# Mixture-of-experts stage: tokens sorted into five slots by router group, with moving weights, in place of every expert on every token

**Trace summary.** One profiled execution on the slowest core, in us unless ns is written; L12 is line 12 of the kernel. 1 busy time (PEld: TensorE's weight loads), 2 busy tenths in 40 slices (PEclk: granted clock), 3 DMA queues, 4 the chain that ended last, 5 costly groups with the idle time before them and its releaser, 6 DMA issues.

```text
span 1240.4 us, 19509 instructions
## 1 busy us (share of the span) xinstructions
PE 1187.7 (96%) x7992; PEld 1057.1 (85%) x7992; DVE 641.2 (52%) x721; ACT 464.5 (37%) x533; POOL 157.2 (13%) x90
## 2 busy tenths in 40 slices
PE   8997999999999999996999999999999989999998
PEld 8985579999999989965498999999989865899997
DVE  2226566565555554056566655555564843655653
ACT  3423323333333333432333333333343864443431
POOL 2433000000000003616000000000046420000000
PEclk9997999999999999997999999999999999999999
DMA  9702634554444338107254554445414035355431
GB/s 314 195 2 87 252 103 171 203 203 193 162 161 194 135 105 237 67 1 235 113 192 183 203 198 164 158 190 203 169 35 170 1 136 203 136 203 195 170 141 68
DMA packets 78562, 193.94 MB, mean 156 GB/s; under 512 B 17648, under 2 KB 48544, under 8 KB 74032
## 3 DMA queue, kind: packets, MB, share of 16 engines
q1 hardware_dynamic: 76368, 184.23, 40.8%
q10 hardware_dynamic: 640, 6.27, 1.3%
q0 software_dynamic: 1504, 2.73, 0.9%
HBM read 192.14 MB, written 1.08 MB: 156 GB/s over the span
## 4 chain that ended last, share of the span: by engine, by line
PE 80%; DVE 7%; issue 6%; ACT 3%; DMA 2%; POOL 1%; DVEq 0%; POOLq 0%; ACTq 0%
PE bank L990 73%; PE bank L1031 2%; DMA WB<-gates_scratch 1%; DVE LNB L1791 1%; PE bank L1083 1%; DVE WA L1517 1%; DMA gates_scratch<-WB 1%; DVE AC L1749 1%; PE bank L1065 1%; POOL QL L547 1%; PE bank L1044 0%; ACT WH L654 0%; PE bank L1190 0%; PE bank L1059 0%; PE bank L1069 0%
## 5 line engine op out<-in xcount | busy, mean ns | idle before, releaser
L990 PE MATMUL bank<-XTH,WH 128*128 128x256 f32 x1280 | 362.8, 283 | 1.3 <-DVE XTL L1734 0.8
L990 PE MATMUL bank<-XTH,WL 128*128 128x256 f32 x1280 | 362.2, 283 | 0.0
L990 PE MATMUL bank<-XTL,WH 128*128 128x256 f32 x1280 | 362.2, 283 | 0.0
L990 PEld LDWEIGHTS bank<-XTH,WH 128*128 128x128 f32 x1280 | 245.5, 192 | 3.5 <-issue 1.0
L990 PEld LDWEIGHTS bank<-XTL,WH 128*128 128x128 f32 x1280 | 245.5, 192 | 1.6
L990 PEld LDWEIGHTS bank<-XTH,WL 128*128 128x128 f32 x1280 | 245.5, 192 | 0.0
L1539 DVE TENSOR_TENSOR WL<-WE,WH 128x2048 fp32r<-128x2048 f32 x80 | 183.1, 2291 | 38.3 <-ACT WH L654 36.3
L654 ACT CAST WH<-WE 128x2048 fp32r<-128x2048 f32 x80 | 151.9, 1903 | 105.7 <-PE bank L990 95.3
L1543 DVE TENSOR_TENSOR WL<-WE,WH 128x2048 fp32r<-128x2048 f32 x48 | 109.9, 2290 | 85.4 <-ACT WH L658 85.4
L990 PE MATMUL bank<-WH,HIDH 128*128 128x512 f32 x384 | 150.3, 391 | 3.1 <-DVE HIDL L1535 1.8
L658 ACT CAST WH<-WE 128x2048 fp32r<-128x2048 f32 x48 | 91.5, 1906 | 158.1 <-PE bank L990 149.2
(11 more groups left out here) (288 smaller groups left out, 1626.6 us busy)
## 6 DMA issues: line engine op xcount, KB each, us to landing
WE<-in_exp_w_gate_up SPq DMA_DIRECT2D x32, 2048.0 KB, 9.0
WE<-in_exp_w_down SPq DMA_DIRECT2D x32, 1024.0 KB, 4.9
WE<-in_w_up SPq DMA_DIRECT2D x16, 1024.0 KB, 5.2
WE<-in_w_down SPq DMA_DIRECT2D x16, 1024.0 KB, 5.6
WE<-in_w_in SPq DMA_DIRECT2D x7, 2048.0 KB, 9.4
WE<-in_w_in SPq DMA_DIRECT2D x8, 1024.0 KB, 8.7
WB<-in_w_out SPq DMA_DIRECT2D x2, 2560.0 KB, 10.5
WB<-gates_scratch ACTq DMA_DIRECT2D x2, 2048.0 KB, 8.6
```

The lines of the kernel that those rows point to most:

```text
L990: ins = nc.tensor.matmul(dst, lhsT, rhs, start=first and n == 0, stop=last and n == len(pairs) - 1)
```

**Timings so far.**

| | before |
|---|---|
| median of 3 runs | 1242.46 us (1239.92 to 1244.7) |
| the profiled execution's own time | 1242.1 us |
| its span, first to last instruction | 1240.4 us |
| mean granted TensorE clock | 0.986 of full |
| PE busy, DVE busy, ACT busy, POOL busy | 96%, 52%, 37%, 13% of the span |
| moved by DMA | 193.94 MB, 156 GB/s over the span |

**Computes.**

```python
grp_score = jnp.sum(lax.top_k(grp, TOP_K)[0], -1)          # grp: 4 groups of 4 experts
sel_group = jnp.argmax(grp_score, -1)
in_group = jnp.repeat(jax.nn.one_hot(sel_group, N_GROUPS) > 0, EXPERTS_PER_GROUP, axis=-1)
_, top_idx = lax.top_k(jnp.where(in_group, biased, -jnp.inf), TOP_K)
sel = jnp.take_along_axis(scores, top_idx, -1)
weights = sel / jnp.sum(sel, -1, keepdims=True)
gates = jnp.sum(jax.nn.one_hot(top_idx, N_EXPERTS, dtype=jnp.float32) * weights[..., None], 1)
h = jnp.einsum('td,edf->tef', t, w_gate_up)                # 16 experts, 1024 -> 2 x 256
a = jax.nn.silu(h[..., :D_EXPERT]) * h[..., D_EXPERT:] * gates[..., None].astype(h.dtype)
y = jnp.einsum('tef,efd->td', a, w_down)                   # 256 -> 1024
```

**Modification.** Each token is put into one of five slots of 128 tokens. Slots 0 to 3 hold the first 128 tokens of groups 0 to 3, and slot 4 the tokens above 128 of the one group that has more. A slot is run through the four experts of its group alone, so a layer has N_UNIT = 20 units (slot, expert) of 128 tokens each.

- **Sorting.** DVE's choice of the group (gsel) goes to the PE, which counts each token's rank in its group ("rank", five float32 products of four columns). DVE turns ranks into places and compares them with a table of 1 to 128 ("place"), which gives a one-hot matrix SEL of 2 tiles of 128 tokens by 640 places. The PE multiplies the token rows (split into X1H and X1L by ACT and DVE, in place of the split of the transposed tokens) by SEL: for slots 0 to 3 eight jobs g0 to g7 of four matmuls with 512 columns, for slot 4 32 matmuls with 128 columns. It transposes SEL (10 tiles) and gathers the gates ("sgate", 10 float32 matmuls of four columns). ACT and DVE split the gathered tokens into XS. keep_warm(26) and keep_warm(10) stand before rank and gather.
- **Units.** The tokens are stationary and the weights move: 8 chunks times three matmuls with 512 columns make gate and up of a unit together. Silu on ACT (128x256), one instruction on DVE for the product with up and the gate, two transposes on the PE, a split of 128x256 on ACT and DVE, and 12 matmuls with 512 columns for down, which accumulate over the slot's four experts in banks sy0 and sy1. When a slot is done ACT and DVE split its output (`slot_high`, `slot_low`) into the place of its tokens.
- **Return.** `scatter` multiplies the transposed SEL by the slots' outputs: 8 matmuls with 512 columns for each of y0 to y3 for slots 0 to 3, and 2 for slot 4.
- **Weights** are loaded in blocks of 1 MB: A and B (the first and the second four chunk rows of gate and up) and D (down). There are six raw places and four pairs of high and low parts. ACT waits, before it writes a pair, for the matmuls that used it four blocks ago; SP waits, before a load, for the low part of the block six before. A group with excess has its weights loaded a second time for slot 4, the group being read from SBUF by SP.
- The gates no longer go through DRAM. The loops over layers and experts are written out (unrolled) on all engines. The loads of the next layer wait for a semaphore raw_free of DVE. The table grows by 128 columns.

```diff
...
-    ("router", 0), ("gatesT", 1),
-    ("y0", 0), ("y1", 1), ("y2", 2), ("y3", 3),
-    ("gate0", 4), ("up0", 5), ("gate1", 6), ("up1", 7),
+    ("router", 0), ("rank", 1),
+    ("g0", 2), ("g1", 3), ("g2", 4), ("g3", 5), ("g4", 6), ("g5", 7), ("g6", 0), ("g7", 1), ("go0", 2), ("go1", 3),
+    ("selT0", 4), ("selT1", 5), ("selT2", 6), ("sgate", 7),
+    ("gu0", 0), ("gu1", 1), ("hT0", 2), ("hT1", 3), ("sy0", 4), ("sy1", 5),
+    ("y0", 6), ("y1", 7), ("y2", 0), ("y3", 1),
...
+N_PAIR, N_RAW = 4, 6
...
+    for n in range(N_UNIT):
+        at["A", n], at["B", n], at["D", n] = 3 * n, 3 * n + 1, 3 * (n + 2) + 2
...
+        def done_with(b, l):
+            kind, n = BLOCK_KIND[b]
+            if kind == "B":
+                return full(f"gu{n % 2}", l, n // 2)
+            if b not in USED:
+                return full("sy1", l, n // PER_GRP)
+            return blk_used, l * len(USED) + USED.index(b) + 1
...
             for t in range(T):
                 sp.dma_start(X[:, t, :], a["x"][0, t * P:(t + 1) * P, :]).then_inc(x_in[t], 16)
...
-                sp.wait_ge(hid_ready, l * N_EXP + 1)
+                sp.wait_ge(raw_free, l * 2 + 1)
...
+                def load_block(kind, n, group):
+                    b = BLOCK_AT[kind, n]
+                    if b - N_RAW in BLOCKS:
+                        sp.wait_ge(*rested(b - N_RAW, l))
...
+                first = [("A", 0), ("B", 0), ("A", 1), ("B", 1), ("D", 0), ("D", 1), ("A", 2), ("B", 2)]
...
-                    for s in range(2):
...
+                def high_block(kind, n):
+                    b = BLOCK_AT[kind, n]
+                    act.wait_ge(*on_raw(b, l))
+                    if turn_of(b, N_PAIR) > 1:
+                        act.wait_ge(*done_with(max(c for c in BLOCKS if c < b and c % N_PAIR == b % N_PAIR), l))
+                    nc.scalar.copy(BH[b % N_PAIR][:, :], raw[b % N_RAW]).then_inc(blk_high[b % N_PAIR], 1)
...
+                def high_rows(t):
+                    act.wait_ge(x1_ready, l * T + t + 1)
+                    nc.scalar.copy(X1H[:, t, :], X[:, t, :]).then_inc(rows_high, 1)
...
                     nc.scalar.copy(XT[:, 2 * n:2 * n + 2, :], bank(f"x1T{n}")[:, :]).then_inc(*took(f"x1T{n}"))
...
+                high_block("A", 1)
...
+                for k in range(KD):
+                    act.wait_ge(*full(f"g{k}", l))
+                    dst = XS_ALL[:, :].rearrange("p (g q) -> p g q", g=N_GRP)[:, :, k * P:(k + 1) * P]
+                    nc.scalar.copy(dst, bank(f"g{k}")[:, :].rearrange("p (g q) -> p g q", g=N_GRP)).then_inc(gathered, 1)
...
+                def gate_of(n):
+                    job = f"gu{n % 2}"
+                    act.wait_ge(*full(job, l, n // 2))
+                    nc.scalar.activation(hsig[n % 2], bank(job)[:, 0:D_EXP], ACT.Silu).then_inc(silu_done, 1)
...
+                def hidden_high(n):
+                    job = f"hT{n % 2}"
+                    act.wait_ge(*full(job, l, n // 2))
+                    nc.scalar.copy(HTH[n % 2][:, :], bank(job)[:, 0:2 * P]).then_inc(hid_high, 1)
...
+                def slot_high(g):
+                    for half in range(2):
+                        act.wait_ge(*full(f"sy{half}", l, g))
+                        nc.scalar.copy(XS[g][:, half * 512:(half + 1) * 512], bank(f"sy{half}")[:, :]).then_inc(y_high, 1)
...
+                for n in range(N_UNIT):
+                    if n + 1 < N_UNIT:
+                        if n > 0:
+                            high_block("A", n + 1)
+                        high_block("B", n + 1)
+                    else:
+                        high_block("D", n)
+                    gate_of(n)
+                    if n >= 1:
+                        high_block("D", n - 1)
+                        hidden_high(n - 1)
+                    if n >= 5 and (n - 5) % PER_GRP == 0:
+                        slot_high((n - 5) // PER_GRP)
...
+                keep_warm("rank", l, 26)
...
+                pe.wait_ge(gsel_ready, l + 1)
+                ranks, first_tile, second_tile = bank("rank"), gsel[:, 0:N_GRP], gsel[:, N_GRP:2 * N_GRP]
+                product(ranks[:, 0:N_GRP], [(before, first_tile)])
+                product(ranks[:, N_GRP:2 * N_GRP], [(ones, first_tile), (before, second_tile)])
+                product(ranks[:, 2 * N_GRP:3 * N_GRP], [(ones, first_tile), (ones, second_tile)]).then_inc(*made("rank"))
...
+                keep_warm("g0", l, 10)
...
+                def gather(dst, k, cols):
+                    return product(dst, [pair for t in range(T) for pair in (
+                        (X1H[:, t, k:D:KD], SEL[:, t, cols]), (X1L[:, t, k:D:KD], SEL[:, t, cols]))])
+                for k in range(KD):
+                    pe.wait_ge(*free(f"g{k}", l))
+                    gather(bank(f"g{k}")[:, :], k, slice(0, N_GRP * P)).then_inc(*made(f"g{k}"))
+                for half in range(2):
+                    pe.wait_ge(*free(f"go{half}", l))
+                    for k in range(4 * half, 4 * half + 4):
+                        ins = gather(tile_of(f"go{half}", k % 4, P), k, slice(N_GRP * P, N_SLOT * P))
+                    ins.then_inc(*made(f"go{half}"))
...
+                    for i in blocks:
+                        ins = nc.tensor.transpose(tile_of(f"selT{n}", i % 4, P), SEL[:, i % 2, (i // 2) * P:(i // 2 + 1) * P].bitcast(F32),
+                                                  ident)
...
+                for g in range(N_SLOT):
+                    ins = product(bank("sgate")[:, g * PER_GRP:(g + 1) * PER_GRP], [
+                        (SEL[:, t, g * P:(g + 1) * P].bitcast(F32), gov[:, t, :]) for t in range(T)])
...
+                def unit_up(n):
...
+                    for part, kind in enumerate(("A", "B")):
+                        b = BLOCK_AT[kind, n]
+                        pe.wait_ge(*rested(b, l))
...
+                        high, low = (w[b % N_PAIR][:, :].rearrange("p (k n) -> p k n", k=KD // 2) for w in (BH, BL))
+                        for k in range(KD // 2):
+                            kk = 4 * part + k
+                            ins = product(bank(job)[:, :], [(xs[:, 0, kk, :], high[:, k, :]), (xs[:, 0, kk, :], low[:, k, :]),
+                                                            (xs[:, 1, kk, :], high[:, k, :])], kk == 0, kk == KD - 1)
+                        if part == 0:
+                            ins.then_inc(blk_used, 1)
+                    ins.then_inc(*made(job))
...
+                    for c in range(2):
+                        ins = nc.tensor.transpose(tile_of(job, c, P), hsig[n % 2][:, c * P:(c + 1) * P], ident)
...
+                def unit_down(n):
+                    b, g = BLOCK_AT["D", n], n // PER_GRP
+                    pe.wait_ge(*rested(b, l))
...
+                            hh, hl = (h[n % 2][:, c * P:(c + 1) * P] for h in (HTH, HTL))
+                            parts += [(hh, high[:, c, cols]), (hh, low[:, c, cols]), (hl, high[:, c, cols])]
+                        ins = product(bank(f"sy{half}")[:, :], parts, n % PER_GRP == 0, n % PER_GRP == PER_GRP - 1)
...
+                def scatter(n, slots):
+                    t, half = n // 2, n % 2
+                    pairs = [(SELT[:, g * SEQ + t * P:g * SEQ + (t + 1) * P], XS[g][:, hl * D + half * 512:hl * D + (half + 1) * 512])
+                             for g in slots for hl in range(2)]
+                    ins = product(bank(f"y{n}")[:, :], pairs, slots[0] == 0, slots[-1] == N_SLOT - 1)
+                    if slots[-1] == N_SLOT - 1:
...
+                    unit_up(n)
+                    if n >= 1:
+                        hidden_T(n - 1)
+                    if n >= 2:
+                        unit_down(n - 2)
+                for n in range(3):
+                    pe.wait_ge(*read(f"selT{n}", l))
+                for half in range(2):
+                    pe.wait_ge(*read(f"sy{half}", l, N_GRP - 1))
+                for n in range(2):
+                    pe.wait_ge(*free(f"y{n}", l))
+                    scatter(n, range(N_GRP))
+                hidden_T(N_UNIT - 1)
+                unit_down(N_UNIT - 2)
+                for n in range(2, 4):
+                    pe.wait_ge(*free(f"y{n}", l))
+                    scatter(n, range(N_GRP))
+                unit_down(N_UNIT - 1)
+                for n in range(4):
+                    if n < 2:
+                        pe.wait_ge(*read(f"sy{n}", l, N_GRP))
+                    scatter(n, range(N_GRP, N_SLOT))
             l = NL
...
+                def low_block(kind, n):
+                    b = BLOCK_AT[kind, n]
+                    dve.wait_ge(*rounded(b, l))
+                    v.tensor_tensor(BL[b % N_PAIR][:, :], raw[b % N_RAW], BH[b % N_PAIR][:, :].bitcast(F32), ALU.subtract
+                                    ).then_inc(blk_low[b % N_PAIR], 1)
...
                 dve.wait_ge(router_in, 32)
...
+                        ins.then_inc(chosen, 1)
...
```

(33 more changed lines are left out.)

372 lines of the change are left out of this document (191 added, 181 removed).

**Forecast.** PE's matmul stream bounds the kernel, at 8.45 us a unit after the change. Way in, 18 units and way out end at 213.7 us against 280.9, 67.2 less a layer: 1242.1 - 134.4 = 1107.7, said 1108, range 1096 to 1140.

**Outcome.** Run time went down by 8.7%.

The changed kernel took 1134.01 us (median of 4 runs, 1133.04 to 1137.12) against 1242.66 us for the kernel before on the same chip: a ratio of 0.9131, with a 95% interval of 0.9106 to 0.9157. The forecast was 1108 with a range of 1096 to 1140. So the direction and the stated range held, but the point is 26 us too low, and the measured time lies 12 us above the forecast's own range of 1098 to 1122, the one without rivals. The execution profiled took 1134.7 us (span 1132.9); against the forecast's own sum of 1107.7 that leaves 27.0 us to find.

What follows compares the result with a forecast made beforehand.

Steps and rivals of the forecast that it cites:

- three rivals: Whole kernel: rounding engines set the pace (1129 us, chance 0.17), DMA sets it (1125, 0.08), clock falls (1124, 0.07).
- the falling clock: Way in: clock halves while the PE waits for SEL, some 8 us of gather cost twice, 16 in both layers; chance 0.07.
- the rival of 355 GB/s: Expert units: DMA sets the pace at 8.9 us a unit, 17 us more, 1125 us; chance 0.08.
- The rounding engines: Expert units: DVE needs 8.1 of 8.45 us, ACT 6.8; as rival, 9.0 us a unit, 1129 us; chance 0.17.
- for slot 4, 32 with 128 columns at 0.112: Way in, slot 4's gather on the PE: 32 matmuls at 0.112 us each, 3.6 us.
- 32 x 0.228: Way in, gather of slots 0 to 3 on the PE: 32 matmuls of 512 columns, 7.3 us.
- 10 transposes 1.3; 20 records of sgate 2.3: Way in, PE work after slot 4's gather: SEL transposes 1.3 us and gate products 2.3 us, first unit at 24.6.
- 2 x 5.5 + 0.25: Start of the expert stage: units 0 and 1 have no down in their turn, lasting until 35.8 us after the router.
- scatter, transposes .25, down, scatter, down: Way out on the PE: scatter 3.6, transposes 0.25, down 2.7, scatter 3.6, down 2.7 us, ending at 200.9.
- about 12 us before ACT needs it: Expert units: a raw block's place is refilled about 12 us early, against 3.0 us of moving it at 355 GB/s.
- Keep_warm(26) holds the PE longer: Way in, before rank: gsel is ready after 2.9 us, but the filling holds the PE for 6.1 us.
- The rest costed at nothing: No time for the next layer's earlier loads, token rows' split, gates' DRAM trip, table or written-out loops; 10 us left either side.

Runs made afterwards that it cites:

- the packed kernel: Changed kernel with each k's 128 columns of the token rows stored side by side, making the gather's stationary operands contiguous: 1111.51 us, ratio 0.8963.
- the reordering: Changed kernel with block D of unit 19 after the silu and gated product of unit 19 on ACT and DVE, instead of before: 1125.26 us, ratio 0.9063.
- the second experiment: Changed kernel with the next layer's first loads released only after the low part of D of unit 19: 1131.73 us, ratio 0.9120.
- the corrected kernel: Changed kernel with packed token rows, block D of unit 19 moved later on ACT and DVE, and 14 instead of 26 fillings before rank: 1102.31 us, ratio 0.8879.
- the one with a stride of two words: Kernel with contiguous token rows, but columns of two neighbouring k interleaved, so the gather's stationary operands have 8-byte strides: 1119.66 us, measured once.

**Why the forecast was right, and where it was not.**

- **The number: the direction by the mechanism, the range in part by luck.** Of the 134.4 us forecast, 108.7 came. The forecast's own range ended at 1122 and was missed. 1134 lies within 1140 only because that bound was drawn over three rivals; the first two did not occur, and the third, the falling clock, came in another place than its working had it. What added the 26 us, a strided operand and a load at the end of the stage, was in no rival.
- **The bound and the pace: right.** The PE's stream set the stage before and sets it now; 8.41 us against 8.45, and the stretch from the first to the 19th hidden part is within 0.6 us of its sum in each layer. That is where the 108 us come from, as said.
- **DMA: right.** It moved 367 GB/s at this pace and 410 when asked for more; the rival of 355 GB/s did not occur. The Trainium skill ("DMA: Bandwidth & Descriptors", Where 436 GB/s comes from) has about 358 GB/s per core as the HBM side's bound, a stack's 716 shared by two cores; the mean of 410 over 116 us, on one core alone, is above it, and the forecast was right to go by its rows.
- **The rounding engines: right as the next bound, wrong in size.** The sum of 8.1 us should have been about 7.6. Taking the distance between the starts of neighbouring records, of the subtractions and of the small operations, instead of their durations would have shown it, and this rival deserved less than 0.17.
- **The failed step: "for slot 4, 32 with 128 columns at 0.112".** That price came from contiguous stationary operands, while the gather's are `X1H[:, t, k:D:KD]`. It took 7.5 us. The step before it, 32 x 0.228, was 0.7 short for the same reason. This is shown by the packed kernel, which gets both forecast values.
- **"10 transposes 1.3; 20 records of sgate 2.3", and "2 x 5.5 + 0.25": right at full clock, and the clock was at half.** The rival of the falling clock was worked out for an idle PE. It came with a PE that was busy, behind slot 4's gather, in transposes, gate products and the first unit, 9.7 us in the two layers. It goes when the gather is packed, though shorter half clocks come up in or near unit 0 in most of the later kernels.
- **The way out: the failed step is "scatter, transposes .25, down, scatter, down" without a wait in between.** The order was costed for the PE alone; the block D of unit 19 was taken to be there. 8.3 us, shown by the reordering. A refill was priced by its bytes, 3.0 us; from issue to landing it took 6.3. In the middle of the stage the raw places were followed in the forecast ("about 12 us before ACT needs it"), at its end they were not: there A, B and D of three units share the last places, and the load is needed at once.
- **Keep_warm: right.** "Keep_warm(26) holds the PE longer" is what happened in layer 1 (6.05 us against 6.1). In layer 0 it took 8.17, since the clock was at half at 180 to 187.
- **The rest costed at nothing: right.** The earlier loads, by the second experiment; for the token rows' split, the DRAM trip and the written-out loops it is argued only, since no stretch of the table has room for them; no run took them apart.

Still open: what takes the clock to half at 180 to 187 in layer 0 and, in the corrected kernel, at 583 to 587. Neither the width of the filling behind the router nor the mixing of narrow and wide work removed them. And by what slot 4's slow gather brings the clock down was not tried; shown is only that the 14 us at half clock go with it, in the packed kernel and in the one with a stride of two words.

**What to carry to other kernels.**

A price for a matmul holds for an operand layout: before a pitch is taken from another product's row, compare not only columns and type, but the stride of the stationary operand, and where it is 32 bytes, look at the load's record and, if it is long, pack the operand when it is written. Price a load by its time from issue to landing, not by its bytes, wherever it is needed at once. At the end of a ring of buffers, follow each engine's order against each load once more; what is twelve microseconds early in the middle can be the last thing that lands. And add up an engine's unit by the starts of neighbouring records, not by their durations.
